# A decoder layer on eight cores: the copies of a key and value cache move from one stage of the weight stream to another

### What does this kernel compute?

```python
def mixer_sample(h, ck_a, cv_a, ck_b, cv_b, conv_state, w_in_l, w_out_l, conv_w_l, sink_l, rel_bias):
    aq, ak, av, bq, bk, bv, cb, u = project(h, w_in_l)
    ka = jnp.concatenate([ck_a.astype(ak.dtype), ak], axis=1)      # 2048 old rows of 6 x 64, then 8 new
    va = jnp.concatenate([cv_a.astype(av.dtype), av], axis=1)
    ...
    new = (ka[:, -A_MAX_WINDOW:], va[:, -A_MAX_WINDOW:], kb[:, -B_WINDOW:], vb[:, -B_WINDOW:],
           u_ext[:, -(CONV_WIDTH - 1):])
    return out, new

def ffn_sublayer(x, g_pre, w_up_l, w_down_l, g_post):
    h = rmsnorm(x, g_pre)
    a = jax.nn.relu(jnp.einsum('btd,df->btf', h, w_up_l))
    return x + rmsnorm(jnp.einsum('btf,fd->btd', a * a, w_down_l), g_post)
```

### What was edited?

The 16 pieces are issued in the first loop over the stream, two behind each of eight units in a row: `kv` 1 and 2, `own` 8 to 12, `kv` 3. The issues between the `up` loads are gone. Sizes, engines, queue and the final wait stay.

```diff
             sp.dma_start(gains[:], d["gains"]).then_inc(gain_in, 16)
+            first_copied = AT["kv", 1]
             for unit in STREAM[:FIRST_UNITS]:
                 load(unit)
+                piece = AT[unit] - first_copied
+                if 0 <= piece < CACHE_PIECES:
+                    copy_cache("a_k", AW, CACHE_PIECES, piece)
+                    copy_cache("a_v", AW, CACHE_PIECES, piece)
                 if unit == ("xo", 0):
...
             for unit in STREAM[AT["out", 4]:]:
                 load(unit)
-                if unit[0] == "up" and unit[1] < 2 * CACHE_PIECES:
-                    copy_cache("a_k" if unit[1] < CACHE_PIECES else "a_v", AW, CACHE_PIECES, unit[1] % CACHE_PIECES)
                 if unit[0] == "up" and unit[1] in (FB - 2, FB - 1):
```

### What does the profiler show before the change?

How to read it: one execution, slowest core, us unless ns; L and a number is a source line. 1 busy time by engine, 2 the same in 40 slices (tenths; PEclk the granted TensorE clock), 3 DMA queues, 4 the chain that set the end, 5 groups by cost and what they waited for, 6 DMA issues and landing times.

```text
span 555.5 us, 9097 instructions; the slowest of 8 cores (538.5 to 555.5 us)
## 1 busy us (share of the span) xinstructions
PE 511.1 (92%) x3563; PEld 474.5 (85%) x3563; DVE 296.9 (53%) x567; ACT 249.3 (45%) x436; POOL 129.0 (23%) x184
## 2 busy tenths in 40 slices
PE   6589999699999976999988997999999999999991
PEld 6589999577799956967778997999999999999991
DVE  2586634294245448856566659553555434444434
ACT  4483611270056424435366465753655543433331
POOL 0010158222310034603230117232323310100002
PEclk9599999889999996899998888888888888999997
DMA  6657620361160415505141895599855455555502
GB/s 180 175 152 224 190 86 1 26 188 52 30 116 1 143 26 110 144 8 139 26 97 46 274 241 134 157 241 215 250 175 175 153 159 174 167 185 186 181 15 78
DMA packets 28427, 73.85 MB, mean 133 GB/s; under 512 B 11021, under 2 KB 13663, under 8 KB 27696
## 3 DMA queue, kind: packets, MB, share of 16 engines
q1 hardware_dynamic: 26640, 71.12, 45.7%
q0 software_dynamic: 1744, 2.15, 2.4%
HBM read 70.76 MB, written 8.68 MB: 143 GB/s over the span
## 4 chain that ended last, share of the span: by engine, by line
PE 46%; DVE 6%; DMA 4%; ACT 3%; issue 3%; POOL 0%; ACTq 0%; DVEq 0%
PE bank L845 11%; PE bank L846 11%; PE bank L847 11%; DMA raw<-in_w 4%; PE squares L1110 2%; PE squares L1102 2%; PE bank L1039 1%; PE bank L1074 1%; PE squares L1094 1%; PE bank L1016 1%; PE bank L1050 1%; ACT w_hi L1250 1%; PE bank L1080 1%; DVE m_lo L1796 1%; ACT L1276 1%
## 5 line engine op out<-in xcount | busy, mean ns | idle before, releaser
L1477 DVE TENSOR_TENSOR w_lo<-raw,w_hi 128x1024 fp32r<-128x1024 f32 x85 | 104.0, 1225 | 75.3 <-ACT w_hi L1250 75.2
L1250 ACT CAST w_hi<-raw 128x1024 fp32r<-128x1024 f32 x85 | 88.7, 1047 | 87.7 <-PE bank L847 72.4
L845 PE MATMUL bank<-m_hi,w_hi 128*128 128x264 f32 x320 | 98.8, 309 | 4.1 <-DVE m_lo L1796 2.8
L847 PE MATMUL bank<-m_hi,w_lo 128*128 128x264 f32 x320 | 97.7, 305 | 0.0
L846 PE MATMUL bank<-m_lo,w_hi 128*128 128x264 f32 x320 | 97.6, 305 | 0.0
L845 PEld LDWEIGHTS bank<-m_hi,w_hi 128*128 128x128 f32 x320 | 69.4, 217 | 6.0 <-DVE m_lo L1796 3.7
L845 PE MATMUL bank<-a_hi,w_hi 128*128 128x264 f32 x256 | 74.0, 289 | 0.0
L846 PE MATMUL bank<-a_lo,w_hi 128*128 128x264 f32 x256 | 73.9, 289 | 0.0
L847 PE MATMUL bank<-a_hi,w_lo 128*128 128x264 f32 x256 | 73.9, 289 | 0.0
L846 PEld LDWEIGHTS bank<-m_lo,w_hi 128*128 128x128 f32 x320 | 69.5, 217 | 0.1
L847 PEld LDWEIGHTS bank<-m_hi,w_lo 128*128 128x128 f32 x320 | 69.4, 217 | 0.0
(11 more groups left out here) (247 smaller groups left out, 1044.1 us busy)
## 6 DMA issues: line engine op xcount, KB each, us to landing
raw<-in_w SPq DMA_DIRECT2D x92, 512.0 KB, 4.5
out_o_a_k_s<-in_cache_a_k SPq DMA_DIRECT2D x8, 382.5 KB, 8.4
out_o_a_v_s<-in_cache_a_v SPq DMA_DIRECT2D x8, 382.5 KB, 12.2
bias_raw<-bias_source SPq DMA_DIRECT2D x24, 96.0 KB, 3.7
raw<-in_dec_k SPq DMA_DIRECT2D x1, 1920.0 KB
dec_v<-in_dec_v SPq DMA_DIRECT2D x1, 1920.0 KB, 11.6
bias_raw<-bias_source SPq DMA_DIRECT2D x12, 104.0 KB, 4.7
x<-in_xq SPq DMA_DIRECT2D x1, 1056.0 KB, 6.4
```

The lines of the kernel that those rows point to most:

```text
L845: pe.matmul(out, w[0], x[0], start=first, stop=False)
L847: return pe.matmul(out, w[1], x[0], start=False, stop=last)
L1250: last = nc.scalar.copy(half(w_hi, unit), raw_of(unit))
L1477: last = nc.vector.tensor_tensor(half(w_lo, unit), raw_of(unit), f32(half(w_hi, unit)), ALU.subtract)
```

### What were the times without the change?

| what | value |
|---|---|
| time, median of 3 runs | 555.58 us (553.71 to 556.59) |
| profiled execution: its own time | 557.34 us |
| profiled execution: span of the slowest core (core 5) | 555.5 us |
| spans of all cores | 538.5 to 555.5 us |
| mean granted TensorE clock, cores 0 to 5 / 6 / 7 | 0.901 to 0.913 / 0.967 / 0.948 |
| TensorE busy, core 5 | 511.1 us (92%) |
| VectorE / ScalarE / GpSimd busy, core 5 | 296.9 / 249.3 / 129.0 us |
| bytes moved by the DMA engines, core 5 | 73.85 MB |
| copy pieces of A's keys, A's values | 8 and 8 x 382.5 KB, median 8.4 and 12.2 us from issue to landing |

### What happened to the run time?

The edit cost 1.6% of the run time.

| | kernel before | kernel changed |
|---|---|---|
| time, median of 4 runs each | 555.75 us (553.71 to 556.59) | 564.5 us (564.13 to 582.24) |
| ratio after / before | | 1.0161, 95% interval 1.0125 to 1.0196 |
| span of the slowest core in the profiled execution | 555.5 us | 562.4 us |

The change costs 8.75 us. In most executions of every kernel here some cores run long stretches, mostly of the up and down stages, at a granted clock of 0.81 where others have 1.00, and which cores these are changes from run to run, so spans of cores are compared only within a lower group (mean clock of the whole execution 0.885 to 0.92) and a higher one (0.935 and up), and the few cores outside both are left out.

A forecast was written before the change was run, and what follows sets the result against it. TensorE was taken as the limit on the slowest core, with free DMA time near the start for the copies. 555.6 + 2 (new idle time) - 0.6 (given back in the up stage) = 557 us, predicted 557.0, range 550 to 564.

The forecast's parts named there:

- taking the copies out of the up stage gives back about 0.6 us: Up stage, 350 to 410 us: TensorE is already the limit, so removing copies returns 0.33 + 0.31 = about 0.6 us.
- the pace just holds: Near stage: a load with its copy pair, 1.31 MB, takes 6.0 us; TensorE needs 6.1 us for its 48 matmuls.
- about 2 us of new idle time come at the start: Start of the near-stage copies: third key tile and next weight tile come late, about 2 us idle, neither recovered nor repeated.
- 3.0 us of slack: Near stage: third key tile's split finished at 54.4 and was wanted at 57.4 us; one copy pair delays it 3.6 us.
- the sum: Whole kernel: 555.6 us before, plus 2 us new idle time, minus 0.6 us given back, gives 557 us.
- slower rival: Near stage: eight cores copying make a load with its pair take 7.5 us, about 566 us total; chance of slower 0.32.
- faster rival: Up stage: copies hold the clock at 0.81; removing them returns some 8 us or more; chance of faster 0.25.

### Why was the prediction wrong?

**The main cause.** The kernel became 1.6% slower (555.75 to 564.5 us) because the near stage's weight tiles now come late behind the copies. A load with two copy pieces, 1.31 MB, took 6.8 us, TensorE uses such a load up in 6.1 us (48 matmuls, at the 157 in 20 us of the kernel before), and the first of the five tiles of the core's own columns (own tiles), issued behind two pairs of copies, took 15.3 us to arrive. The split of the last own tile started 15.1 us later than before (88.9 against 73.9 us, medians of the eight cores). GpSimd's convolution, which needs that tile, stored its last row 10.2 us later, and the small load that GpSimd issues behind it holds TensorE: it went on at 117.0 us instead of 107.1. From there the delay is carried along: the output stage began 9.8 us later (the reload of the residual is issued at 299.7 us before and 309.5 us after). With one copy piece behind each load instead of two, and the other half left between the up loads, TensorE went on at 110.0 us, against 106.7 to 109.7 us in the three kernels without these copies in the near stage, and cores ended within about 1 us of cores of the kernel before at a like clock. Whether the tiles are late because they stand behind the copies in one queue or because the DMA engines are full (0.97 to 0.99 busy) stays open.

**That taking the copies out of the up stage gives back about 0.6 us.** This held for the cores that set the time. On the slowest core of either profile the way from that reload to the first output row takes 246.4 us before and 245.5 after. Without any copies the cores at the lower clock ended 1.0 us earlier, those at the higher clock 2.7 us.

**That the pace just holds, at 6.0 us for a load with its pair of copies against TensorE's 6.1.** This step failed. The 218 GB/s behind the 6.0 us were all the traffic of the up stage, where one piece, not two, stands behind a load. In the near stage all traffic came to 204 to 209 GB/s on the slowest core, and the five loads with their pairs got 191 of it, 6.8 us for each. A margin of 0.1 us in 6 was no margin. On that core the split of the first own tile started 7.6 us later than before, that of the last 15.9 us later.

**That about 2 us of new idle time come at the start, which the later pace neither recovers nor repeats.** This was mis-sized at the start and wrong on what follows. At the start it was 2.9 us on the slowest core: 0.7 us for the third key tile, which had been given 3.0 us of slack, and 2.2 us for the first own tile, which came at 61.24 us when TensorE ran out of work at 61.4. Three cores then idled a second time for over 1 us, the slowest for 2.75 us near 73 us. And the sum had no term for the convolution and the load behind it, which wait for the last own tile and through which the loss reached the later stages on every core.

**The clock behind idle time** was missing from the sum too. After its first idle stretch TensorE of the slowest core ran 4 us at a granted 0.65, after the second 4 us at 0.63, in the busy time by stretches of 4 us:

```profile
60.00:64.00 4.00, 1.79 (x11) 1.51 (x11) 1.23 (x1) 1.86 (x3) 0.00 (x0) 0.92 0.86 142
64.00:68.00 4.00, 4.00 (x24) 4.00 (x24) 0.00 (x0) 0.00 (x0) 0.00 (x0) 0.65 1.15 275
68.00:72.00 4.00, 4.00 (x33) 3.82 (x32) 0.00 (x0) 1.05 (x1) 0.00 (x0) 1.00 0.72 153
72.00:76.00 4.00, 1.25 (x10) 1.03 (x9) 3.17 (x7) 1.59 (x3) 0.75 (x1) 1.00 1.03 216
76.00:80.00 4.00, 4.00 (x24) 4.00 (x23) 2.29 (x5) 3.94 (x5) 0.00 (x0) 0.63 1.02 216
```

24 matmuls fit where 33 do at full clock. So 5.7 us of idle time between 56 and 90 us cost TensorE of this core an estimated 9.2 us. That this comes close to the loss is chance: cores without the second stretch, and the kernel in which it was taken away, went on as late.

**The key store** was not foreseen either: the prediction's slower rival let the last copies reach GpSimd's late row stores, but beside the copies it was the first key store that took 14.7 us, with VectorE standing 9.2 us behind it. It explains the second idle stretch on the slowest core and yet not the time. With a third key buffer, so that VectorE need not wait for that store, the stretch vanished there; yet over eleven executions cores at the higher clock ended at 547.7 us all the same, as those of the changed kernel did. TensorE went on at 115.3 us in one profile of that kernel and at 117.6 in another, against 117.0, because the last own tile and the convolution behind it came no more than about 0.5 us earlier by the medians of the eight cores.

**The slower rival**, a load with its pair at 7.5 us and 566 us in all, is what came: 6.8 us and 564.5 us. It had been given the lesser chance. Its reason, that eight cores copy at once while all stream weights, is not shown, as no run had fewer cores.

**The faster rival**, that the copies hold the clock of the up stage at 0.81, fell: without any copies it was 0.81 in the same stretches, 350 to 410 us.

### What carries over to other kernels?

Free DMA time in a stage is room for copies only as far as they do not stand ahead of loads that the stage waits for: add up the bytes ahead of each load, take the rate from a stretch with the same mix, and want a margin of more than the rate's own spread. Here 0.92 MB a load fit into 6.1 us but for about 1 us at the start, and 1.31 MB did not fit. Then follow the late tile past the engine that multiplies it: here the delay went through GpSimd's convolution and a small load behind it. An idle stretch of TensorE can cost more than its length (5.7 us became an estimated 9.2 on one core), and a wait found in the trace is not the cause before taking it away has moved the end.

### What did the runs show of the hardware that was not expected?

The clock of the up and down stages differs between cores in one execution: in the changed kernel's profile core 1 had 0.81 from 380 to 410 us and core 2, at the same matmuls, 1.00 (224 and 250 matmuls in 30 us). Neighbouring cores (0 and 1, 2 and 3, and so on) mostly have it together. Of 24 executions of the kernel before, 20 had cores with a mean clock of 0.885 to 0.92, whose median span is 555.4 us against 541.9 us of the cores at 0.935 and up. Since the slowest core counts, these 13.5 us decide more than any change here: the changed kernel with a third key buffer took 553.5 us as a median of four executions, where one had such cores, and 570.5 us as a median of seven, where all had cores at this clock or lower. What decides which cores get it is open.

The Trainium skill, page "TensorE: Matmul & The Clock Gate", Part 1, tells of a current limiter that holds a whole die at 13/16 of the full clock under dense load. The level agrees with the 0.81 of the rows. The reach does not: cores 0 and 1 stood at 0.81 while cores 2 and 3 of the same die had 1.00, and there the measurement decides. In another execution of the changed kernel all four cores of that die did stand at 0.79 to 0.81 together, from 42 to 90 us.
